# Stick-breaking attention: VectorE's eviction of a projection half moved in front of a tile's rounding and low part

### What does this kernel compute?

```python
z = jnp.einsum('bqhd,bkhd->bhqk', qb, kb) * scale
mask = s_idx[None, :] < t_idx[:, None]
log_fail = jnp.where(mask, jax.nn.log_sigmoid(-z), 0.0)
after = lax.cumsum(log_fail, axis=3, reverse=True) - log_fail
log_a = jax.nn.log_sigmoid(z) + after
a = jnp.where(mask, jnp.exp(log_a), 0.0)
outs.append(jnp.einsum('bhqk,bkhd->bqhd', a.astype(v.dtype), vb))
```

### What was edited?

In the loop over the tiles, `split(p)` now stands behind the call of `evac2`, where it stood in front of it:

```diff
                 softplus(0)
                 for p in range(NP):
-                    split(p)
+
                     if c < 3 and p % 2 == 0 and p:
                         evac2((p // 2 - 1) // 2, c + 1, (p // 2 - 1) % 2)
+                    split(p)
                     if p == 0 and c:
                         head_mean(2 * c - 2)
```

### What does the profiler show before the change?

The page is one execution under the profiler, slowest core; times in us unless marked ns, Lnnn a source line. Parts: engine busy times, 40 slices in busy tenths (PEclk is TensorE's granted clock), DMA queues, the critical chain, the costliest instruction groups (busy, mean ns, idle before and its releaser), DMA issues.

```text
span 2573.9 us, 28774 instructions
## 1 busy us (share of the span) xinstructions
PE 2354.7 (91%) x10304; PEld 1819.0 (71%) x10304; DVE 1612.1 (63%) x1852; ACT 1112.5 (43%) x1779; POOL 1197.5 (47%) x845
## 2 busy tenths in 40 slices
PE   8988886989999999999988987797899999999978
PEld 6866554768888887887755554484688878888757
DVE  7888863396565667466557566547766656444656
ACT  4255545244444443223055656505566652222331
POOL 1000000358877878776311110042677767777553
PEclk9989987989999999999989998798999999999989
DMA  3211100413434439963100000112356577966112
GB/s 129 58 32 32 33 17 1 172 41 123 160 111 179 164 115 351 379 234 113 39 17 25 17 9 1 78 69 82 147 237 267 231 296 303 365 258 256 50 33 90
DMA packets 88156, 342.10 MB, mean 133 GB/s; under 512 B 22288, under 2 KB 22288, under 8 KB 75088
## 3 DMA queue, kind: packets, MB, share of 16 engines
q1 hardware_dynamic: 87360, 335.86, 34.9%
q10 hardware_dynamic: 656, 4.41, 0.4%
HBM read 224.16 MB, written 116.27 MB: 132 GB/s over the span
## 4 chain that ended last, share of the span: by engine, by line
PE 70%; DVE 11%; issue 9%; ACT 6%; POOL 3%; DMA 1%; SPq 0%; DVEq 0%; POOLq 0%; ACTq 0%
PE ps L990 45%; PE ps L755 16%; PE ps L1228 2%; POOL turn_weights L666 1%; DVE operand L2296 1%; PE ps L1203 1%; PE ps L1160 1%; DVE sb_weights L2625 1%; ACT sb_e L1757 1%; DVE sb_softplus_lo L2610 1%; ACT sb_e L1755 1%; DMA weight_raw<-w_out 1%; ACT sb_e L1759 1%; DVE conv_out L2099 1%; DVE operand L2298 1%
## 5 line engine op out<-in xcount | busy, mean ns | idle before, releaser
L990 PE MATMUL ps<-operand,turn_weights 128*128 128x512 f32 x3192 | 743.6, 395 | 23.3 <-DVE operand L2296 11.6
L990 PEld LDWEIGHTS ps<-operand,turn_weights 128*128 128x128 f32 x3192 | 605.0, 190 | 161.3 <-issue 23.1
L666 POOL TENSOR_TENSOR turn_weights<-turn_raw,turn_weights 128x512 fp32r<-128x512 f32 (+1 forms) x330 | 443.5, 1354 | 238.3 <-ACT turn_weights L1348 237.4
L628 POOL TENSOR_TENSOR weight_hi<-weight_raw,zero_col 128x1024 fp32r<-128x1024 f32 (+1 forms) x42 | 83.8, 1995 | 944.8 <-PE ps L755 688.1
L990 PE MATMUL ps<-hidden_operand,turn_weights 128*128 128x512 f32 x2268 | 518.4, 390 | 3.5 <-issue 1.9
L990 PEld LDWEIGHTS ps<-hidden_operand,turn_weights 128*128 128x128 f32 x2268 | 426.2, 188 | 95.6 <-issue 5.4
L2478 DVE TENSOR_TENSOR branch_out<-ps,branch_out 128x1024 f32<-128x1024 f32 x172 | 210.5, 1224 | 203.1 <-PE ps L990 202.1
L1348 ACT ACTIVATE turn_weights<-turn_raw 128x512 fp32r<-128x512 f32 (+1 forms) x330 | 205.1, 623 | 266.0 <-PE ps L990 257.1
L755 PE MATMUL ps<-input_lo,weight_hi 128*128 128x512 f32 x816 | 261.6, 403 | 17.6 <-DVE gate_lo L2802 15.8
L755 PE MATMUL ps<-input_hi,weight_hi 128*128 128x512 f32 x688 | 229.2, 415 | 27.9 <-DVE input_lo L2057 10.3
L755 PE MATMUL ps<-input_hi,weight_lo 128*128 128x512 f32 x688 | 217.6, 398 | 0.0
(11 more groups left out here) (314 smaller groups left out, 3445.3 us busy)
## 6 DMA issues: line engine op xcount, KB each, us to landing
hidden_operand<-hidden_kept SPq DMA_DIRECT2D x91, 1024.0 KB, 7.9
hidden_kept<-hidden_parts SPq DMA_DIRECT2D x54, 1024.0 KB, 8.8
hidden_kept<-hidden_parts SPq DMA_DIRECT2D x27, 1536.0 KB, 5.9
turn_raw<-w_ff SPq DMA_DIRECT2D x40, 512.0 KB, 4.1
turn_raw<-w_mlp SPq DMA_DIRECT2D x32, 512.0 KB, 4.3
turn_raw<-w_mlpd SPq DMA_DIRECT2D x32, 512.0 KB, 4.4
turn_raw<-w_ffd SPq DMA_DIRECT2D x20, 512.0 KB, 4.6
weight_raw<-w_out SPq DMA_DIRECT2D x16, 512.0 KB, 3.5
```

What stands on the lines that cost most here:

```text
L628: pool_.tensor_tensor(WH[:, slot, 0:width], raw, ZERO[:].to_broadcast([P, width]), ALU.add).then_inc(s["w_hi"], 1)
L666: pool_.tensor_tensor(place(p, 1), place(p, 1, WT) if raw is None else raw, bits(place(p, 0)), ALU.subtract).then_inc(s["st_lo"], 1)
L990: ins = mm(PS[:, b, :], weights(p, w, k), tokens(p, a, k), start=(FRESH[p] and k == 0 and step == 0), stop=(k == n - 1 and step == 2), ski ...
```

### How long did it take before?

| | |
|---|---|
| median of 3 runs | 2570.45 us (2567.76 to 2574.14) |
| the profiled execution | 2575.64 us, span 2573.9 us |
| TensorE busy, share of the span | 2354.7 us, 91% |
| VectorE | 1612.1 us, 63% |
| ScalarE | 1112.5 us, 43% |
| GpSimd | 1197.5 us, 47% |
| mean granted TensorE clock | 0.951 of full speed |
| the three sets that evac2 runs in | about 1296 to 1565 us of the span |

### Did it help?

The edit hardly moved the run time (+0.39%).

The changed kernel is slower: 2583.89 us median of 7 runs, against 2574.14 us median of 7 runs of the kernel before taken alongside, a ratio of 1.0039 with a 95% interval of 1.003 to 1.0048, so some 10 us (7.7 to 12.4). The profiled execution has a span of 2584.2 us (2573.9 before).

A forecast was written before the change was run, and what follows sets the result against it. TensorE's list was taken to set the time (busy 82.4 of 93.0 us in a set with evictions). Terms 15.3 + 4.7 - 7.8 + 0.2 = +12.4 us on the 2570.45 us median gave 2582.9 us, range 2567 to 2590.

The forecast's parts named there:

- What is behind GpSimd is blocked, what reads PSUM is not: After tiles 3 and 7: VectorE's cast and low part don't run beside GpSimd's instructions; eviction and softplus do, 0.69 us each.
- Tile 8, waiting: Three sets: VectorE's low part follows GpSimd's and ends 2.6 us later each, on TensorE's path.
- Tile 8, the clock: TensorE idle 4.2 of 5 us brings the lower clock: 2.5 us each, ends 0 and 3.3.
- Tile 4 of set 0: Both parts fall behind GpSimd: 3.1 us of delay plus 1.6 for the clock, +4.7 us.
- Tile 4 of sets 1 and 2: Eviction runs under GpSimd, L1178 starts 2.6 us earlier, clock gives 1.3: -3.9 us each, -7.8 together.
- The mean's move in tile 2: In sets 1 and 2 the mean moves 0.8 us up; z(5) does not, as it waits for add_sums.
- Tiles 2, 6 and 10 nothing: No unit finishes there, so GpSimd is out of it: +0.2 us in tile 2 of set 0, otherwise nothing.
- The sum: All three sets together: 15.3 + 4.7 - 7.8 + 0.2 = +12.4 us.
- I pass the delay on in full: After the three sets TensorE leads, so the whole +12.4 us was added to the program's time.
- The clock that holds: Rival: idle gaps of 2 us and the broken 4.2 us cost no clock; -0.1 us, 2570.4 us, chance 0.13.
- VectorE first: Rival: in tile 8 VectorE's low part precedes GpSimd's, +0.4 us each; total -1.7, 2568.7 us, chance 0.15.

The follow-up runs named there:

- the filled gap: Eviction ahead of cast and low part in tile 8 only, plus unread TensorE matmuls before L1174 and L1178, against the kernel before: ratio 1.0021.
- the second experiment: Eviction ahead of cast and low part only in tile 4 of the three sets, otherwise the order of the kernel before, against that kernel: ratio 0.9999.
- the best reordering alone: Eviction ahead only in tile 4 of sets 1 and 2, no added GpSimd wait, against the kernel before: 2566.3 us against 2573.14, ratio 0.9976.

### Why was the prediction right?

- **What is behind GpSimd is blocked, what reads PSUM is not.** Right, in the changed kernel's rows and by the experiments with GpSimd held back. Predicted 1.8 to 2 us for the cast of tile 8 and 3.3 for its low part, measured 1.88 and 3.28.
- **Tile 8, waiting.** 2.6 us each was the prediction. In the changed kernel L1178 starts 2.55 us later after z(9) in all three sets, and 2.57 to 2.60 is what the filled gap measures. GpSimd's low part went first, as taken from the one row of before.
- **Tile 8, the clock.** 2.5 us was chosen between 0 and 3.3; it is 2.2 in the mean (6.48 / 3), and it differs by place. In the changed kernel L1178 to z(10) took 8.11, 6.89 and 8.29 us in sets 0, 1 and 2, at a mean clock of 0.65, 0.78 and 0.64, where all three took 5.53 or 5.54 before: 2.6, 1.4 and 2.8 us. That a value picked between two known cases came so near the mean is partly luck. The prediction also took the full clock behind a gap of 1.78 us as what such a gap brings, and the second experiment has the same gap followed by 0.76.
- **Tile 4 of set 0.** +4.7 against +4.66, and in its parts: L1178 3.29 us later (3.3 predicted), and 1.37 us more from there to z(6) (1.4, which is 1.6 less 0.2), with the clock at 0.73.
- **Tile 4 of sets 1 and 2.** The weakest term: -3.9 each against -2.73 and -3.67. The start of L1178 moved nearly as predicted, by -2.52 and -2.50 us (-2.6). The term that missed is the clock's share, set at half the old price: -1.3 us, and measured -0.22 in set 1 and -1.18 in set 2. In set 1 the lower level stood nearly as long as before: 0.61 in the mean from L1178 to z(6), as the windows view of the changed kernel has it:

```profile
1421.40:1429.00 7.60, 7.53 (x24) 4.78 (x24) 2.29 (x5) 2.00 (x4) 0.00 (x0) 0.61 0.19 69
```

  The mean's move in tile 2 behaved as written, 1.0 us gained and given back at z(5).
- **Tiles 2, 6 and 10 nothing.** Right to 0.3 us in the trace.
- **The sum.** +12.4 for the stage, +12.55 in the trace, where tile 8 gave 1.0 us less than its +15.3 and tile 4 of sets 1 and 2 1.4 us less than its gain of 7.8, so two misses cancel. For the program the ratio says 10 us and its interval just reaches 12.4: "I pass the delay on in full" missed by some 2 us. That the forecast of 2582.9 us stood 1.0 from the measured median is luck in part, as the kernel before measured 3.7 us slower with more runs (2574.14) than the median it was made from.
- **The rivals.** The clock that holds was priced right, 2.6 us per tile 8. VectorE first was right in its waiting, 0.4 us against 0.55 in set 0, but it had no term for the clock, which took 1.6 us more in each of the other two sets. What was not seen is that the kernel before stands on a similar edge in tile 4 of sets 1 and 2: its cast starts 0.04 us behind GpSimd.

### What carries over to other kernels?

When an instruction that reads PSUM is moved ahead of ones that read two SBUF operands or copy within SBUF, ask what GpSimd starts at that moment. Here the finished unit released both, and the eviction's 0.7 us put the following pair behind 4.7 us of GpSimd (1354.51 to 1359.19). It paid more here to give GpSimd's background work a wait of its own, so that it starts when VectorE's urgent pair is done, than to reorder VectorE around it: that was worth 0.5 to 0.7%, in either order, and the best reordering alone 0.2%. And a delay on TensorE's path is to be priced twice, once as waiting and once as the lower clock behind it, which was 45% of the loss in tile 8, though from 1.4 to 2.8 us in one place or the other.

### What did the runs show of the hardware that was not expected?

A lead of a few hundredths of a microsecond between VectorE and GpSimd decides microseconds: the same 128x256 cast took 0.28 us when it started 0.02 us ahead of GpSimd's instruction, and 2.01 us when it started 0.04 us behind it, and with what followed tile 4 was 5.7 us shorter. And of two waiting low parts GpSimd's went first in every case where it had asked before VectorE's cast was done, even where the cast ended only 0.07 us after GpSimd's low part had started, and VectorE's could start at the earliest 0.03 us after that (1418.78, 1418.85 and 1418.88 in tile 4 of set 1 of the changed kernel). And the same gap of TensorE, 1.78 and 1.75 us behind the same work, was followed once by the full clock and once by 1.5 us of loss at the lower one.
